# Decay and rate products of both directions in three groups per turn, and the key-norm maxima between two scans

## What was changed

The eight separate products of a turn become three groups. The first holds the latent half of the decay, the second the context halves of decay and rate (side by side in one bank), the last the latent half of the rate. In a group the two directions alternate in pieces of 128 columns, direction 0 writing one bank and direction 1 the other. In a layer's first turn (t = 0), where no scan runs, the groups use banks 2 to 7; in all others banks 0 and 1. The first group stands behind all k products, the second behind the first half of r, the last behind the second half of r. ScalarE's sigmoids and raw copies are reordered to match. In the second layer the second norm half lands in bank 1 instead of 0. VectorE takes `r_shift(0)` ahead of the sums, and both norm maxima between the two directions' sums. Five kinds of `WEAVE` strings change with the number of steps.

```diff
-UP_ORDER = ((0, 0), (1, 1), (1, 0), (0, 1))
+UP_ORDER = dict(lw=((0, 0), (1, 0), (1, 1), (0, 1)), la=((1, 1), (0, 1), (0, 0), (1, 0)))
+UP_GROUPS = dict(first=(("lw", 0, 0),), both=(("lw", 1, 0), ("la", 1, 256)), last=(("la", 0, 0),))
+UP_BANK = dict(first=2, both=4, last=6)
...
+        def lands(l, name, j):
+            return j if name == "kkn" and l == DEPTH - 1 else LANDS[name][j]
+        def up_bank(t, group, d):
+            return d + (0 if t else UP_BANK[group])
...
+                def up_group(t, group):
+                    if t >= KT:
+                        return
+                    g = KT * l + t
...
+                    name, half, at = UP_GROUPS[group][-1]
+                    for d in DIRS:
+                        hold(up_bank(t, group, d), (sw if name == "lw" else sa).at(g, UP_ORDER[name].index((d, half))))
+                    for name, half, at in UP_GROUPS[group]:
+                        (a, b), n, src, ev = HALVES[half], "lw la".split().index(name), LW if name == "lw" else LA, lw if name == "lw" else la
+                        for c in range(a, b, P):
+                            for d, h in UP_ORDER[name]:
+                                if h != half:
+                                    continue
+                                mm = pe.matmul(bank(up_bank(t, group, d), a=at + c - a, z=at + c - a + P), lhsT=ups_block(g, n, side(d)),
+                                               rhs=slot(src, c, c + P)[side(d)], start=True, stop=True, skip_group_check=True)
+                                if c + P == b:
+                                    mm.then_inc(ev.sem, 1)
+                    yield
...
                     yield from k_tiles(t, 1, 2, 4)
-                    yield from decay_tile(t, 0)
                     yield from k_tiles(t, 1, 4, 6)
-                    yield from decay_tile(t, 1)
                     yield from k_tiles(t, 1, 6, 8)
-                    yield from decay_tile(t, 2)
+                    yield from up_group(t, "first")
                     yield from r_tiles(t, 0, 0, 2)
-                    yield from decay_tile(t, 3)
                     yield from r_tiles(t, 0, 2, 4)
-                    yield from rate_tile(t, 0)
                     yield from r_tiles(t, 0, 4, 6)
-                    yield from rate_tile(t, 1)
                     yield from r_tiles(t, 0, 6, 8)
+                    yield from up_group(t, "both")
                     yield from r_tiles(t, 1, 0, 2)
-                    yield from rate_tile(t, 2)
-                    yield from r_tiles(t, 1, 2, 4)
-                    yield from rate_tile(t, 3)
                     yield from norm_tile(t, 0)
-                    yield from r_tiles(t, 1, 4, 6)
+                    yield from r_tiles(t, 1, 2, 6)
                     yield from norm_tile(t, 1)
                     yield from r_tiles(t, 1, 6, 8)
+                    yield from up_group(t, "last")
...
                     yield from raw_k_half(0)
+                    yield from raw_k_half(1)
                     yield from decay_gate(0)
                     yield from decay_gate(1)
-                    yield from raw_k_half(1)
-                    yield from decay_gate(2)
-                    yield from decay_gate(3)
+                    yield from raw_r_half(0)
                     if prep:
                         act.wait_ge(*sk.at(g, 3))
                         act.activation(slot(kr(g, 1, 0)), slot(K_), ACT.Square, scale=vec("kk", t)).then_inc(kksq.sem, 1)
                         yield
+                    yield from decay_gate(2)
                     yield from rate_gate(0)
+                    yield from decay_gate(3)
                     yield from rate_gate(1)
-                    yield from raw_r_half(0)
+                    yield from raw_r_half(1)
                     yield from rate_gate(2)
                     yield from rate_gate(3)
-                    yield from raw_r_half(1)
...
+                    yield from r_shift(0)
+                    yield from chunk_sums(0)
+                    yield from norm_max(0)
+                    yield from norm_max(1)
+                    yield from chunk_sums(1)
                     if prep:
                         dve.wait_ge(*ll.at(g, 1))
...
-                    yield from r_shift(0)
-                    yield from norm_max(0)
-                    yield from norm_max(1)
                     yield from r_shift(1)
```

More of the change, by code:

```diff
@@ L161 @@
 NTURNED = 13
-LANDS = dict(mean=(1, 1), bonus=(1, 0), lw=(0, 0, 0, 1), la=(1, 1, 0, 0), kkn=(0, 0), var=(1, 1), gu=(0, 0))
+LANDS = dict(mean=(1, 1), bonus=(1, 0), kkn=(0, 0), var=(1, 1), gu=(0, 0))
 BLOCKS = ["w0", "w1", "u0", "w2", "u1", "g0", "u2", "g1", "g2"]
@@ L168 @@
 WEAVE.update((("PE", 0, t), (
-    "xxddxdxxdxsdssddddssxxsxdxdddxddxdddsdxdsdsdddsdddsssddsdddsdddsddsdsddsddddssddsdsddsdddssdssddddss"
-    "ddsdssssssssssssssssssssssssssssssssssssssss")) for t in (1,))
+    "xxddxdxxdxsdssddddssxxsxdxdddxdxddddsdsddxsddsddsddsdsddsddsddddsdsdssdsddssdsddsdddssdssddddssddsds"
+    "sssssssssssssssssssssssssssssssssssssss")) for t in (1,))
 WEAVE.update((("PE", 0, t), (
-    "xxdsxsdssdxxssxdxxdddxsddsdddsxddddsddxdsddddsddsddsdsddsxddsdddsddsdddsdddsddddsddsdxddsdddsdsdssss"
-    "sddssdsssdsssddsdssdssssssssssssssssssssssdsssssss")) for t in range(2, KT))
+    "xxdsxsdssdxxssxdxxdddxsddsdddsxddddsdxdddsdsddsddsddsddsxdsddsdddsdddsddsdsdddsdxddsdddsdsdsssssddss"
+    "dsssdsssddsdssdssssssssssssssssssssssdsssssss")) for t in range(2, KT))
 WEAVE.update((("PE", 0, t), (
@@ L182 @@
 WEAVE.update((("V", 0, t), "sssttttsststpssssssssssssspppspspsssspppssssspspsppsstpspsspspspsppppppsppsssssssssssssssssss") for t in (1,))
-WEAVE.update((("V", 0, t), "ttssssttsstssstsssstpstsspssssspssspssssppspsspppspsssspssssppppppsppssssptstsssstsssspspstspspsstp") for t in range(2, KT))
+WEAVE.update((("V", 0, t), "ttssssttsstssstsssstpstsspssssspssspssssppspssppsppsssspssssppppppsppssssptstsssstsssspspstspspsstp") for t in range(2, KT))
 WEAVE.update((("V", 0, t), "tsststsststsssssststsssstssspssspspspppssssptstsssppsssssssttsssssssssspsspsppspspspsssspppppp") for t in (KT,))
@@ L186 @@
 WEAVE.update((("PE", 1, t), (
-    "ddddxsdxxssxsddxdssxdxxdddddddssdddsxdxsdsxdddddssdddsddsdssdsdssdsddxddsdsxddddsddssssssddsdssssssd"
-    "sssssssdssssssssssssssssssssssssss")) for t in (1,))
+    "ddddxsdxxssxsddxdssxdxxddddddddsxsdxsddsddsxddsddsdsdsdsssssdsddxddsdsxddddsddssssssddsdssssssdsssss"
+    "ssdssssssssssssssssssssssssss")) for t in (1,))
 WEAVE.update((("PE", 1, t), (
-    "xxsssdsxssxxdxxddddsxdsdxsddddsdddsdddsdddxsdsddsddsddsddsddsxdsddsxdsdsddxsddddsddsdsssddssdsssssds"
-    "ssdssssdddsssssssssssssssssssssssssss")) for t in range(2, KT))
+    "xxsssdsxssxxdxxddddsxdsdxsddddsddddsddsdxsddsddsddsddxsdsxdsdssdsdsddxsddddsddsdsssddssdsssssdsssdss"
+    "ssdddsssssssssssssssssssssssssss")) for t in range(2, KT))
 WEAVE.update((("PE", 1, t), (
@@ L196 @@
 WEAVE.update((("A", 1, t), "xxxsxsxsspxssxssxpppxpppxppxpppppppppppspsxxsspssssssssssssspssssssss") for t in (1,))
-WEAVE.update((("A", 1, t), "xxsssxxxsssssxxxpppppppxpxpppppxxpssspxpspppsspssssssppsppspssssssssssps") for t in range(2, KT))
+WEAVE.update((("A", 1, t), "xxsssxxxsssssxxxpppxppxppppppppxxpssspxpspppsspssssssppsppspssssssssssps") for t in range(2, KT))
 WEAVE.update((("A", 1, t), "xxxsssxsxsxsssxxpppppxxxssxxsssssssssssssssssssssss") for t in (KT,))
 WEAVE.update((("A", 1, t), "pppxxx") for t in (KT + 1,))
-WEAVE.update((("V", 1, t), "tssstttsstssssssspsspssppssspppssssssssppstsspsspspppssspppspspsspppspssspsssssssssssssss") for t in (1,))
-WEAVE.update((("V", 1, t), "tssssttstssssssststssspssssspsspspssssspsppspppsspssssssspppppppssssptspssstsssspsspsstspsspt") for t in range(2, KT))
+WEAVE.update((("V", 1, t), "tssstttsstssssssspsspssppssssppsssspsssppstsspsspspppssspppspspsspppspssspsssssssssssssss") for t in (1,))
+WEAVE.update((("V", 1, t), "tssssttstssssssststssspssssspsspspssssspsppsppspspssssssspppppppssssptspssstsssspsspsstspsspt") for t in range(2, KT))
 WEAVE.update((("V", 1, t), "stssttsssttssssssssstssssssspspssssstsssstsptsssssspsppsppsssppspsssppsssssspssspspsp") for t in (KT,))
@@ L645, in state_sum, with up_result @@
             return bank((6 if n < 8 else 4) + d, rows, n % 8 * C, n % 8 * C + C)
+        def lands(l, name, j):
+            return j if name == "kkn" and l == DEPTH - 1 else LANDS[name][j]
+        def up_bank(t, group, d):
+            return d + (0 if t else UP_BANK[group])
+        def up_result(t, name, j):
+            d, half = UP_ORDER[name][j]
+            group, at = [(k, at) for k, parts in UP_GROUPS.items() for n, h, at in parts if (n, h) == (name, half)][0]
+            a, b = HALVES[half]
+            return bank(up_bank(t, group, d), a=at, z=at + b - a)
         def wk(c, rows=slice(0, P), a=0, b=P):
@@ L1049, in single @@
                     a, z = HALVES[half]
-                    b = LANDS[name][j]
+                    b = lands(l, name, j)
```

(26 more changed lines are left out.)

## What the kernel has to compute

```python
zr = short_conv(h @ w_in, rwkv_shift)          # r, k, v and the low-rank columns
k  = zr[..., OFF_K:OFF_V]
kk = to_heads(k * k_k)
kk = kk * lax.rsqrt(jnp.maximum(jnp.sum(kk * kk, -1, keepdims=True), 1e-24))
for d, (ow, oa) in enumerate(((OFF_WF, OFF_AF), (OFF_WB, OFF_AB))):
    lw = w0[d] + jnp.tanh(zr[..., ow:ow + 64]) @ w_up[d]      # contraction over 64
    decay = jnp.exp(-jnp.exp(-jax.nn.softplus(-lw) - 0.5))
    a = jax.nn.sigmoid(a0[d] + zr[..., oa:oa + 64] @ a_up[d]) # contraction over 64
    k_d = k * (1.0 + (a - 1.0) * k_a)
# then a scan over the tokens per direction: S = S * w - (S kk) (kk a)^T + v k_d^T ; y = S r
```

## Baseline

| | |
|---|---|
| time, median of 3 | 4062.14 us |
| the profiled execution: its own time, its span | 4078.1 us, 4076.3 us |
| busy: TensorE (PE), VectorE (DVE), ScalarE (ACT) | 3883.9, 1687.4, 1147.3 us |
| TensorE busy in the 700 us from 200 to 900 us (first layer's turns) | 673.94 us |
| mean granted TensorE clock | 0.984 |

### Its profile

How to read it: one execution, slowest core, us unless ns; L and a number is a source line. 1 busy time by engine, 2 the same in 40 slices (tenths; PEclk the granted TensorE clock), 3 DMA queues, 4 the chain that set the end, 5 groups by cost and what they waited for, 6 DMA issues and landing times.

```text
span 4076.3 us, 111810 instructions
## 1 busy us (share of the span) xinstructions
PE 3883.9 (95%) x51352; PEld 2547.9 (63%) x51352; DVE 1687.4 (41%) x2721; ACT 1147.3 (28%) x2003; POOL 550.6 (14%) x436
## 2 busy tenths in 40 slices
PE   7999999999999999999999989999999999999998
PEld 3566666666555555655555556666666556678887
DVE  2555566654862111322231255555555422122232
ACT  3444444442122000200000344444444221021001
POOL 0000000000022221122232000000000023213443
PEclk8999999999999999999999999999999999999999
DMA  5000000000333222211112300000010253242224
GB/s 205 25 9 25 25 25 25 25 23 28 114 121 108 92 89 95 78 62 54 61 62 67 128 25 9 23 23 23 23 34 21 65 195 115 83 145 88 88 86 131
DMA packets 76337, 277.40 MB, mean 68 GB/s; under 512 B 8672, under 2 KB 13024, under 8 KB 75488
## 3 DMA queue, kind: packets, MB, share of 16 engines
q1 hardware_dynamic: 67968, 235.96, 18.1%
q10 hardware_dynamic: 6624, 29.04, 1.9%
q0 software_dynamic: 1280, 5.24, 0.3%
HBM read 256.58 MB, written 13.63 MB: 66 GB/s over the span
## 4 chain that ended last, share of the span: by engine, by line
PE 88%; DVE 5%; ACT 4%; issue 3%; DMA 1%; POOL 0%; ACTq 0%; DVEq 0%; SPq 0%; POOLq 0%
PE psum L1156 17%; PE psum L1670 16%; PE psum L1040 12%; PE psum L741 9%; PE psum L1467 9%; PE psum L1602 6%; PE psum L1052 5%; PE psum L1562 3%; DVE arena L2359 3%; PE psum L1625 2%; PE psum L1188 2%; PE psum L732 2%; PE psum L1000 2%; PE psum L1018 1%; DMA ring<-w_stream_in 1%
## 5 line engine op out<-in xcount | busy, mean ns | idle before, releaser
L1156 PEld LDWEIGHTS psum<-arena 32*32 32x32 f32 (+3 forms) x40512 | 696.3, 117 | 369.0 <-issue 296.0
L1156 PE MATMUL psum<-arena 32*32 32x32 f32 (+4 forms) x40512 | 789.4, 207 | 97.5 <-issue 65.7
L1040 PE MATMUL psum<-arena,ring 128*128 128x512 f32 (+1 forms) x1408 | 575.8, 526 | 2.8 <-ACT arena L1858 1.6
L741 PE MATMUL psum<-arena,ring 128*128 128x512 f32 (+1 forms) x1264 | 460.5, 522 | 3.8 <-DVE arena L2552 3.8
L741 PEld LDWEIGHTS psum<-arena,ring 128*128 128x128 f32 x1264 | 237.8, 190 | 228.7 <-issue 199.1
L1670 PE MATMUL psum<-arena 128*128 128x384 f32 (+1 forms) x1344 | 368.6, 432 | 0.0
L1040 PEld LDWEIGHTS psum<-arena,ring 128*128 128x128 f32 x1408 | 240.2, 191 | 144.2 <-issue 117.7
L1670 PEld LDWEIGHTS psum<-arena 128*128 128x128 f32 x1344 | 255.4, 190 | 106.4
L1670 PE MATMUL psum<-arena,ring 128*128 128x384 f32 (+1 forms) x1008 | 278.5, 432 | 0.0
L2991 POOL DMA_DIRECT2D ya_spill<-arena x16 | 8.8, 553 | 1989.7 <-DVE arena L2552 1989.7
L1670 PEld LDWEIGHTS psum<-arena,ring 128*128 128x128 f32 x1008 | 191.5, 190 | 79.6
(11 more groups left out here) (175 smaller groups left out, 4432.2 us busy)
## 6 DMA issues: line engine op xcount, KB each, us to landing
ring<-w_stream_in SPq DMA_DIRECT2D x440, 512.0 KB, 3.7
x_spill<-arena ACTq DMA_DIRECT2D x2, 3072.0 KB, 8.7
arena<-x_spill ACTq DMA_DIRECT2D x16, 384.0 KB, 6.4
arena<-ya_spill ACTq DMA_DIRECT2D x6, 768.0 KB, 6.0
ring<-w_stream_in ACTq DMA_DIRECT2D x8, 512.0 KB, 6.7
arena<-x_in ACTq DMA_DIRECT2D x1, 3072.0 KB, 14.3
arena<-ups_in SPq DMA_DIRECT2D x16, 192.0 KB, 2.4
ya_spill<-arena POOLq DMA_DIRECT2D x8, 384.0 KB, 6.5
```

Source lines behind the costliest of these rows:

```text
L741: mm = eng.matmul(psum[0:lhs[k].shape[-1], tile, a - off:b - off], lhsT=lhs[k], rhs=rhs[k][:, a:b], start=(k == 0), stop=(k == len(lhs) - ...
L1040: mm = pe.matmul(bank(j, z=b - a), lhsT=w[k], rhs=hs[k][:, a:b], start=(k == 0), stop=(k == KT - 1))
L1156: return pe.matmul(out, lhsT=lhs, rhs=rhs, start=start, stop=stop, skip_group_check=True)
```

## On the chip

New time over old: 0.9947, so faster.

The changed kernel took 4043.85 us (median of five runs, 4036.47 to 4052.08) against 4064.48 us for the kernel before on the same chip: a ratio of 0.9947, with a 95% interval of 0.9935 to 0.9959. It is 0.5% faster, about 21 us, where 41 us had been forecast (4062.1 to 4021). The profiled execution took 4042.05 us, its span is 4040.2 us. The profiled execution of before stood some 14 us above the median of its runs, so the difference of the two spans, 36 us, is larger than that of the medians.

A forecast was written before the change was run, and what follows sets the result against it. TensorE was taken to set the time, at 88% of the chain: 4062.1 us less 58.0 us of its work plus 17.1 us of bank waits gives 4021 us, range 3988 to 4052 us.

The forecast's parts named there:

- Direction and the saving of TensorE's work: Decay and rate products: pieces on opposite array halves take 51.2 us instead of 117.1 us, so TensorE loses 65.9 us.
- at the chain's share of 88%, 58 us of it comes off the end: Whole span: of 65.9 us of TensorE work removed, 58 us shortens it, as TensorE makes up 88% of the chain.
- The price of a piece: Each 64-partition by 128-column piece costs 0.133 us, like the scan's products of this form; 384 take 51.2 us.
- The banks: Banks 0 and 1, before each turn's first group: waiting for ScalarE's copies adds 1.07 us per turn, 17 us in all.
- The strongest way to the other side: Two groups per turn wait 2.93 us each for ScalarE to empty banks: 94 us, giving 4090 us; slower, chance 0.08.

## Afterwards

### Why the prediction fell short

**Direction and the saving of TensorE's work: right.** The forecast said that two directions on opposite halves of the array overlap, and that TensorE would lose work. The decay and rate products went from 117.1 to 64.4 us of TensorE time, and the kernel became faster, 4064.48 to 4043.85 us. The time lies in the range, but the gain, 21 us, is half of the 41 us forecast.

**The step that failed: "at the chain's share of 88%, 58 us of it comes off the end".** The forecast took TensorE's share of the chain as the share of removed work that the end would feel. In the 14 turns in which the scan is woven in, 46 us of the work left (14 of 16 turns of 117.1 less 64.4 us), and these turns became only about 12 us shorter. TensorE was busy there for 38 us less and idle for 26 us more; 23 us of this rise has no releaser in the profile ("issue").

The main cause is how TensorE's program arrives. It comes in blocks of 256 instructions (412 transfers of 16,384 bytes), which never start less than 3.27 us apart. A burst of the scan's 32x32 products uses up three quarters of a block in 1.02 us, and the long dense products between the bursts give the next block time to arrive. The change shortened these products. 86 of the 89 longer "issue" waits stand at the same place of a block. Over the whole kernel the "issue" idle grew from 70 to 93 us, and with it came more time at the 1.2 GHz level of the clock: in the woven turns 34 us before and 78 us after, and the granted clock went from 0.99 to 0.98 and 0.96 in the two layers.

This was shown from three sides. Cutting the same products to small pieces, 37 us of TensorE work less with the same number of instructions, made the kernel 15 us slower (4058.43 us, 111 us of issue idle, clock 0.971). Doubling their columns, 44.5 us more work, cost only 10 us (4053.46 us, 79 us of issue idle, clock 0.985). Halving the instructions of the scan's bursts left 2.7 us of issue idle, raised the clock to 0.991 and took 61 us more off the span than off TensorE's busy time. What is not shown: how the shortfall divides between the waits and the clock, and how much of the growth comes from the products' new places in the program rather than from their being shorter. Doubling the columns took back 14 of the 23 us.

**The price of a piece: too low.** The forecast took 0.133 us from the scan's products and 51.2 us for all 384; they took 64.4 us, 0.168 each. A group undisturbed takes 1.16 us for 8 pieces, 0.145 each, and in the run with half the scan's instructions, with the waits gone and the clock up, the same groups took 56.7 us. So more than half of the 13 us came with the waits and the lower clock as well.

**The banks: the term did not occur.** The forecast allowed 17 us of waits for ScalarE to empty the two banks. TensorE's waits for ScalarE and VectorE at the dense products were 11.8 us before and 9.7 us after. So this error hid part of the other one: without the 17 us the forecast would have been 58 us, of which 21 came. And the forecast gave nothing to the first turn of each layer, where the groups land in six free banks: with these groups in two banks the kernel took 4054.91 us, 11 us more, over half of the gain.

**The strongest way to the other side,** 94 us of waits for ScalarE, did not occur. What did stand against the change was in the page of before and was not read: 65.7 us of "issue" idle ahead of the scan's matmuls, the largest wait of TensorE, with no releaser named.

```profile
L1156 PE MATMUL psum<-arena 32*32 32x32 f32 (+4 forms) x40512 | 789.4, 207 | 97.5 <-issue 65.7
```

### What to carry to other kernels

An engine that is 95% busy need not be bound by its work alone. Where many tiny instructions alternate with long ones, look at the idle time that the profile puts down to nothing, and count instructions: if it stands at the same place in every block of 256, as 86 of 89 such waits did here, the long instructions may be what hides the arrival of the next block, and making them shorter may gain little or lose. Here, halving the instructions of the bursts took 61 us off TensorE's idle time (in a run that leaves part of the computation out), while the shorter dense products added to it. And a small product split over two halves of the array could be left whole: two products of 512 columns (256 in the context halves) by turns took 60.2 us in all, pieces of 128 columns 64.4 us.

### What the runs showed of the hardware that was not expected

Less work can mean a lower clock. Over the runs of each kernel the mean granted clock was 0.984 to 0.988 before, 0.978 to 0.982 with the change and 0.969 to 0.974 with the pieces cut down to 32 columns by 32 features. Of the 29 waits for a block of over 1 us in the changed kernel's woven turns, 15 were followed within 4 us of their start by a fall to 1.2 GHz. Two turns of the changed kernel in layer 0 show the cost; in the second the clock fell twice, for 3.4 us each:

```profile
662.85:772.25 109.40, 101.26 (x2776) 72.20 (x2777) 65.08 (x100) 50.62 (x92) 0.54 (x1) 1.00 0.07 23
772.25:884.46 112.21, 103.84 (x2776) 73.14 (x2776) 65.08 (x100) 50.63 (x92) 0.54 (x1) 0.97 0.11 36
```

At a granted clock of 0.97 TensorE was busy 2.6 us longer with the same number of instructions. The Trainium skill ("TensorE: Matmul & The Clock Gate", Part 1) says that the gate follows how busy the engine has been; the trace agrees, in that the clock fell 13 times in the woven turns, each time within 4 us of the start of a wait of over 1 us.

Two float32 products of 64 partitions by 512 columns on opposite halves of the array took 1.32 us together (42.1 us for 32 such pairs, in a run of the changed kernel with the column halves left whole), where one alone had taken 1.12 us (71.7 us for 64 in the kernel before).
